# A third pair of inner tiles by seven products in output pairs 3 and 4 of an fp32 encoder's feed-forward block

## The chip, the cores and the metric

One Trainium2 chip, eight cores, one program; each core computes its own 128 of the 1024 tokens (and, for the layers that look back, the 640 tokens of its window). The metric is the device time of the slowest core in microseconds (us).

## The reference, cut to what matters

Two layers of an encoder trunk in fp32, width 1024. The change lies in the feed-forward part of the first layer, which each core computes for its window of 640 tokens:

```
def squared_relu_mlp(h, w1, w2):          # w1: 1024 x 4096, w2: 4096 x 1024
    return jnp.square(jax.nn.relu(h @ w1)) @ w2
...
x = x + squared_relu_mlp(rms_norm(x, ffn_norm[layer]), w_ffn_in[layer], w_ffn_out[layer])
```

## The kernel before

Features lie on the 128 partitions, tokens along the free dimension. The hidden width of 4096 is worked through in four blocks of 1024 (`fb` 0 to 3). A block has a way up (four output pairs `j`, 28 products of twelve matmuls) and a way down: `h @ w2`, whose result is eight tiles of 128 features by 640 tokens, added to the residual `X`. The way down goes by output pairs `i` = 0 to 3 (the title counts them 1 to 4), and its inner dimension is eight tiles, the hidden tiles of this block.

**Seven products.** Two output tiles, two inner tiles and the two halves of the tokens (320 columns each) form a 2 by 2 by 2 block product. In the plain form that is eight products of a 128x128 weight tile with 320 columns; by Strassen's scheme it is seven, M1 to M7, of sums of weight tiles with sums of hidden tiles. In the way down the first `MIXED` = 2 pairs of inner tiles (tiles 0 to 3) go by seven products, the other four tiles plainly (S11, S12, S22, S21). fp32 precision comes from splitting both operands into a rounded high part and a low rest, and from three matmuls per product: high by high, high by low, low by high. An output pair is so 7 x 2 x 3 + 4 x 4 x 3 = 90 matmuls, in eleven steps in the order of `DOWN`: M1, M5, M2, M6, M3, S11, M7, S12, M4, S22, S21. Only in pair 0 does S11 come after M7.

**Items and slots.** Weights for one or two steps form an item; six items an output pair: (M1, M5), (M2, M6), (M3, M7), S1 (for S11 and S12), M4, S2 (for S22 and S21). ScalarE writes an item's high part (`split_item` on ScalarE, L1118, L1131, L1133), VectorE its low part (L1863, L1866) and the weight sums that later items need (L1855; the first one by `first_sum`, L1833). An item needs a slot: high and low parts have 3072 columns each, used as six halves of 512. `places` gives each item the half that comes free first, and ScalarE waits for the step that used it last.

**VectorE's order.** It works through one list written out by hand, in which every instruction waits for its own signals, and everything behind a waiting one waits too. `down_add(fb, i, n, ...)` (L1980) adds a finished step into `X`: n = 0 for M1, 1 for M5, 2 for M6, 3 for S11, 4 for M7, 5 for S12, 6 for S22, 7 for S21. TensorE reuses accumulators, so it waits before M6 for add 0, before M3 for add 1, before M7 for add 2 and before M4 for adds 3 and 4. Between the adds stand the items of the next pair (`x` is the first item of the next pair). In block 0 `scale_pair` (four instructions, L1998) scales the residual before it is added to; in block 3 `next_tile` (L1985) and `next_low` (L1591 and L1601 or L1604) prepare the next layer's input. Sums of hidden tiles for the seven products are made in the way up (`sum_tiles`, `sum_hi`, `sum_lo`). After block 3 TensorE goes on with the unit `U_K1` (L583), for which VectorE's `split(U_K1)` and add 6 must be done.

Weight units (512 KB each) are loaded by SyncE's queue into four landing places (`LAND`), each as the item that read the old contents is ready.

## Time and profile before

| | |
|---|---|
| median of 3 runs | 954.25 us (954.16 to 973.91) |
| the profiled execution | 954.89 us |
| its span (slowest core; cores 952.0 to 953.0) | 953.0 us |
| TensorE busy | 940.1 us (99%) |
| VectorE busy | 710.3 us (75%) |
| ScalarE busy | 505.5 us (53%) |
| mean granted TensorE clock, all cores | 0.998 to 0.999 |

The median stands 0.64 us under the profiled execution, and that execution's time 1.9 us over its own span. All times of the trace are counted from the start of the span.

### The profile page before, as it was taken

What the parts mean: (1) busy time and instruction counts of PE and PEld (TensorE: products, weight loads), DVE (VectorE), ACT (ScalarE), POOL (GpSimd) and SP (SyncE); (2) the same over time, 40 slices, a digit from 0 to 9 for tenths busy, and PEclk for the clock granted to TensorE, in tenths of its full rate; (3) what the DMA queues carried; (4) which work ended last, traced back from release to release, by engine and by line L of the source; (5) the groups of instructions that cost most, each with busy time, mean ns of one, the idle gap of its engine ahead of it and who ended that gap; (6) DMA issues with size and microseconds to landing.
All of it is one profiled execution on the core that took longest, in us unless ns stands there. A gap on an engine that the chain in (4) does not pass through costs nothing.

```text
span 953.0 us, 15487 instructions; the slowest of 8 cores (952.0 to 953.0 us)
## 1 busy us (share of the span) xinstructions
PE 940.1 (99%) x6001; PEld 890.9 (93%) x6001; DVE 710.3 (75%) x1229; ACT 505.5 (53%) x919; POOL 16.0 (2%) x33
## 2 busy tenths in 40 slices
PE   9999999999999999999999999999999999999997
PEld 7799999999999999999999999999988899978885
DVE  5875676766789887797769866989843366689896
ACT  5612333444467633674357534775434455589985
POOL 0100000010000000000000000000000010000000
PEclk9999999999999999999999999999999999999999
DMA  8621111243212222223222321222274164299994
GB/s 253 189 67 45 45 61 52 67 128 116 67 45 90 89 89 67 70 88 110 68 67 96 105 87 48 89 89 89 67 224 141 45 174 172 70 312 312 341 321 166
DMA packets 32520, 114.77 MB, mean 120 GB/s; under 512 B 3920, under 2 KB 5072, under 8 KB 32320
## 3 DMA queue, kind: packets, MB, share of 16 engines
q1 hardware_dynamic: 29808, 103.30, 33.5%
q0 software_dynamic: 2496, 10.47, 3.7%
q8 instruction: 48, 0.79, 0.3%
q14 instruction: 24, 0.20, 0.1%
q10 hardware_dynamic: 144, 0.02, 0.0%
HBM read 113.25 MB, written 0.52 MB: 119 GB/s over the span
## 4 chain that ended last, share of the span: by engine, by line
PE 88%; DVE 6%; ACT 2%; issue 2%; DMA 1%; SPq 1%; DVEq 0%; ACTq 0%
PE PS L758 20%; PE PS L583 19%; PE PS L596 18%; PE PS L790 18%; PE PS L939 5%; PE PS L588 2%; DMA M<-x_in 1%; DVE W_lo L1866 1%; DVE X L1980 1%; DVE R L1604 1%; PE PS L1009 1%; PE PS L996 1%; PE PS L638 1%; DVE raw L1855 1%; PE PS L981 1%
## 5 line engine op out<-in xcount | busy, mean ns | idle before, releaser
L790 PE MATMUL PS<-A_hi,W_hi 128*128 128x320 f32 x384 | 118.8, 309 | 0.4 <-DVE X L1980 0.4
L790 PE MATMUL PS<-A_hi,W_lo 128*128 128x320 f32 x384 | 118.7, 309 | 0.0
L790 PE MATMUL PS<-A_lo,W_hi 128*128 128x320 f32 x384 | 118.4, 308 | 0.0
L1866 DVE TENSOR_TENSOR W_lo<-raw,W_hi 128x512 fp32r<-128x512 f32 (+1 forms) x160 | 84.8, 554 | 16.0 <-ACT W_hi L1133 9.5
L1150 ACT CAST W_hi<-raw 128x1024 fp32r<-128x1024 f32 x51 | 53.3, 1047 | 60.3 <-PE PS L583 29.8
L1588 DVE TENSOR_TENSOR W_lo<-raw,W_hi 128x1024 fp32r<-128x1024 f32 x51 | 62.2, 1221 | 27.5 <-ACT W_hi L1150 26.8
L1980 DVE TENSOR_TENSOR X<-X,PS 128x320 f32<-128x320 f32 x128 | 60.4, 484 | 27.3 <-PE PS L790 26.2
L758 PE MATMUL PS<-G_lo,W_hi 128*128 128x320 f32 x256 | 79.0, 309 | 0.0
L758 PE MATMUL PS<-G_hi,W_hi 128*128 128x320 f32 x256 | 79.0, 309 | 0.0
L758 PE MATMUL PS<-G_hi,W_lo 128*128 128x320 f32 x256 | 78.9, 308 | 0.0
L1118 ACT ACTIVATE W_hi<-raw 128x512 fp32r<-128x512 f32 x96 | 60.1, 633 | 27.1 <-PE PS L790 24.8
L790 PEld LDWEIGHTS PS<-A_hi,W_hi 128*128 128x128 f32 x384 | 72.1, 188 | 0.9 <-DVE X L1980 0.9
L790 PEld LDWEIGHTS PS<-A_lo,W_hi 128*128 128x128 f32 x384 | 72.1, 188 | 0.0
L790 PEld LDWEIGHTS PS<-A_hi,W_lo 128*128 128x128 f32 x384 | 72.1, 188 | 0.0
L1133 ACT ACTIVATE W_hi<-raw 128x256 fp32r<-128x256 f32 x96 | 38.2, 414 | 58.7 <-DVE raw L1855 44.5
L583 PE MATMUL PS<-G_hi,W_hi 128*128 128x320 f32 (+1 forms) x272 | 63.8, 316 | 0.0
L583 PE MATMUL PS<-G_hi,W_lo 128*128 128x320 f32 (+1 forms) x272 | 62.2, 309 | 0.0
L583 PE MATMUL PS<-G_lo,W_hi 128*128 128x320 f32 (+1 forms) x272 | 62.1, 309 | 0.0
L758 PE MATMUL PS<-T_hi,W_hi 128*128 128x320 f32 x192 | 59.5, 310 | 0.0
L758 PE MATMUL PS<-T_lo,W_hi 128*128 128x320 f32 x192 | 59.3, 309 | 0.0
L758 PE MATMUL PS<-T_hi,W_lo 128*128 128x320 f32 x192 | 59.3, 309 | 0.0
L596 PE MATMUL PS<-W_hi,G_hi 128*128 128x512 f32 x136 | 53.8, 396 | 0.0
(334 smaller groups left out, 2477.4 us busy)
## 6 DMA issues: line engine op xcount, KB each, us to landing
raw<-weights SPq DMA_DIRECT2D x129, 512.0 KB, 3.7
X<-weights SPq DMA_DIRECT2D x24, 512.0 KB, 11.6
in_g<-weights SPq DMA_DIRECT2D x16, 512.0 KB, 11.3
spare<-weights SPq DMA_DIRECT2D x9, 512.0 KB, 12.2
M<-weights SPq DMA_DIRECT2D x9, 512.0 KB, 11.7
M<-bias_in POOLq DMA_DIRECT2D x13, 320.0 KB, 10.3
X<-x_in SPq DMA_DIRECT2D x8, 320.0 KB, 9.3
X<-x_in POOLq DMA_DIRECT2D x8, 320.0 KB, 9.2
```

The lines of the kernel that those rows point to most:

```text
L583: last = pe.matmul(PS[:, pair_of(c) + half, 0:width], w[:, P * k:P * (k + 1)], x[:, k, first + width * half:first + width * (half + 1)], s ...
L588: last = pe.matmul(PS[:, 4 + c % 2, 0:PRE], w[:, P * k:P * (k + 1)], x[:, k, :], start=(n == 0 and i == 0), stop=(n == KT - 1 and i == 2))
L596: last = pe.matmul(to, x, w_part(u, w)[:, cols], start=start and i == 0, stop=stop and i == 2)
L758: last = pe.matmul(up_ps(j, bank), item_w(x, w)[:, P * m:P * (m + 1)], b, start=start and m == 0 and i == 0, stop=(m == PAIRS_FB - 1 and i ...
L790: last = pe.matmul(down_ps(i, bank), down_w(fb, i, name, w)[:, P * m:P * (m + 1)], b, start=start and m == 0 and p == 0, stop=(m == len(ti ...
L939: last = pe.matmul(PS[:, half, 0:HW], w[:, P * k:P * (k + 1)], x[:, k, HALO + HW * half:HALO + HW * (half + 1)], start=(k == 0 and i == 0) ...
L1118: act.activation(blocks4(item_w(x, 0)), product_raw(fb, j, name), ACT.Copy, scale=-1.0 if name in MINUS else 1.0).then_inc(up_hi, 1)
L1133: last = act.activation(blocks4(down_w(fb, i, name, 0)[:, 0:P * MIXED]), down_raw(fb, i, name), ACT.Copy, scale=-1.0 if name in MINUS_DOWN ...
L1150: act.copy(w_part(u, 0), landed_at(u)).then_inc(w_hi, 1)
L1588: dve.tensor_tensor(w_part(u, 1), landed_at(u), w_part(u, 0).bitcast(F32), ALU.subtract).then_inc(w_lo, 1)
L1866: last = dve.tensor_tensor(lo, of(name), hi, ALU.subtract)
L1980: dve.tensor_tensor(quarter(k, half), quarter(k, half), down_ps(i, bank), sign).then_inc(down_read, 1)
```

## The change

In output pairs 2 and 3 (the title's 3 and 4) of every block a third pair of inner tiles (tiles 4 and 5) goes by seven products too. Such a pair has nine items, one for each step except that S1 and S2 still serve two, each in a cell of 384 columns: the 3072 columns are then eight cells instead of six halves, and `places` looks for the aligned place whose latest user comes free first. The operand sums of the third inner pair (`late_part`, `late_part_hi`, `late_part_lo`: four sums, four high and four low parts) are made in output pair 1, the last low part in pair 2, in the space of the hidden tiles that are no longer needed. Further, VectorE's list is rearranged: `scale_pair(0)` after product M2 of the last up pair instead of after M3 (ScalarE's two scale rows after M6 instead of M7), the other `scale_pair` after add 4 instead of after add 6, in pair 0 `tile_lo`, two splits and add 4 before item `x`, `next_tile` of the odd tile at the start of the next pair, `next_low` behind item `x`. The squares of the next layer's norm go to another scratch place (`SQ2`).

The diff, without the lines that only rename indices (`ITEMS * fb` to `UP_AT[fb]` and the like):

```diff
@@ -94,6 +94,8 @@
 SUMS = ("M5", "M7", "M6", "M3")
 MINUS = ("M6", "M7", "M4")
 MINUS_DOWN = ("M1",)
+LATE_OF = ("M5", "M6", "M7", "M4")
+LATE_HI_AT = (1, 5, 7, 10)
 HALF_SLOTS = 2 * SLOTS
 EARLY = HALF_SLOTS - 1
 
@@ -113,19 +115,61 @@
 
 MIXED = 2
 DOWN = ("M1", "M5", "M2", "M6", "M3", "S11", "M7", "S12", "M4", "S22", "S21")
-DOWN_ITEMS = (("M1", "M5"), ("M2", "M6"), ("M3", "M7"), ("S1",), ("M4",), ("S2",))
-DOWN_STEP_ITEM = {"M1": 0, "M5": 0, "M2": 1, "M6": 1, "M3": 2, "M7": 2, "S11": 3, "S12": 3, "M4": 4, "S22": 5, "S21": 5}
+LATE_FROM = {0: 2, 1: 2, 2: 2, 3: 2}
 DOWN_FIRST = ("M1", "M5", "M2", "M6", "M3", "M7", "S11", "S12", "M4", "S22", "S21")
-DOWN_LAST = ("M5", "M6", "M7", "S12", "M4", "S21")
-DOWN_AHEAD = {1: 0, 3: 1, 6: 2, 7: 3, 8: 4, 10: 5}
+TWO_MIXED = (("M1", "M5"), ("M2", "M6"), ("M3", "M7"), ("S1",), ("M4",), ("S2",))
+THREE_MIXED = (("M1",), ("M5",), ("M2",), ("M6",), ("M3",), ("S1",), ("M7",), ("M4",), ("S2",))
+CELL = P * (MIXED + 1)
+AHEAD_OF_TWO = {1: (0,), 3: (1,), 6: (2,), 7: (3,), 8: (4,), 10: (5,)}
+TWO_AHEAD_OF_THREE = {1: (0,), 3: (1,), 5: (2,), 7: (3,), 8: (4,), 9: (5,), 10: (6,)}
+THREE_AHEAD_OF_THREE = {2: (0,), 3: (1,), 4: (2,), 5: (3,), 7: (4,), 8: (5,), 9: (6,)}
+THREE_AHEAD_OF_UP = {2: (0,), 4: (1,), 6: (2,), 7: (3,), 8: (4,), 10: (5,)}
 READS = 8
 STEPS = PRODUCTS + PAIRS_FB * len(DOWN)
-ITEMS = PRODUCTS + PAIRS_FB * len(DOWN_ITEMS)
...
+def mixed_in(fb, i):
+    return MIXED + (0 < LATE_FROM.get(fb, PAIRS_FB) <= i < PAIRS_FB)
+def down_items(fb, i):
+    return THREE_MIXED if mixed_in(fb, i) > MIXED else TWO_MIXED
+def sums_ahead(fb, m):
+    return 3 * (MIXED * fb + m) + len(LATE_OF) * sum(before in LATE_FROM for before in range(fb))
+def down_ahead(fb, i):
+    if mixed_in(fb, i) == MIXED:
+        return TWO_AHEAD_OF_THREE if mixed_in(fb, i + 1) > MIXED else AHEAD_OF_TWO
+    return THREE_AHEAD_OF_UP if i == PAIRS_FB - 1 else THREE_AHEAD_OF_THREE
+UP_AT, DOWN_AT, WHERE = [], {}, []
+for _fb in range(FB):
+    UP_AT.append(len(WHERE))
+    WHERE += [(_fb, None, _n) for _n in range(PRODUCTS)]
+    for _i in range(PAIRS_FB):
+        DOWN_AT[_fb, _i] = len(WHERE)
+        WHERE += [(_fb, _i, _c) for _c in range(len(down_items(_fb, _i)))]
+    DOWN_AT[_fb, PAIRS_FB] = len(WHERE)
+N_ITEMS = len(WHERE)
...
-                slots = [(-1, 2 * place + half, before) for place, before, _ in free for half in (0, 1)]
-                for x in range(ITEMS * FB):
-                    _, slot, before = slots.pop(0)
-                    items.append((slot, before))
-                    slots = sorted(slots + [(last_step(x), slot, ("step", last_step(x)))], key=lambda of: of[0])
-                ends = sorted((max(step for step, slot, _ in slots if slot // 2 == place), place) for place in range(first))
+                held = [(-1, n, D * place + BANK * half, BANK, before)
+                        for n, (place, before, _) in enumerate(free) for half in (0, 1)]
+                for x in range(N_ITEMS):
+                    size, choices = item_size(x), []
+                    for at in range(0, D * first - size + 1, size):
+                        over = [h for h in held if h[2] < at + size and at < h[2] + h[3]]
+                        choices.append((max(h[0] for h in over), min(h[1] for h in over), at, over))
+                    _, _, at, over = min(choices, key=lambda of: of[:3])
+                    latest = max(over, key=lambda h: h[0])
+                    items.append((at, latest[4]))
+                    step = last_step(x)
+                    held = [h for h in held if not (at <= h[2] and h[2] + h[3] <= at + size)]
+                    held.append((step, first + x, at, size, ("step", step)))
+                ends = sorted((max(h[0] for h in held if h[2] < D * (place + 1) and D * place < h[2] + h[3]), place)
+                              for place in range(first))
...
+        late_hi_of, late_lo_of = ([alias(f"late_{name}{n}", [P, HW], F32R, m_at + 4 * (c_at + HW * at))[:, :]
+                                   for n, at in enumerate(order)] for name, order in (("hi", (2, 6, 0, 5)), ("lo", (3, 7, 1, 4))))
+        late_raw = (h_diff, h_diff, c1[0][:, HW:WIN], c2[0][:, 0:HW])
...
+            def hidden_diff(m):
+                return (late_hi_of[0], late_lo_of[0]) if m == MIXED else hidden_right(2 * m)
             def hidden_sum(n, m):
+                if m == MIXED:
+                    return late_hi_of[n + 1], late_lo_of[n + 1]
                 return TH_hi[:, n, m, :], TH_lo[:, n, m, :]
...
+                    if m == MIXED and name in LATE_OF and i == LATE_FROM[fb]:
+                        pe.wait_ge(h_sum_ready, sums_ahead(fb, MIXED) + LATE_OF.index(name) + 1)
...
+            def late_part_hi(fb, n):
+                seq = sums_ahead(fb, MIXED)
+                act.wait_ge(t_made, 3 * PAIRS_FB + seq + n + 1)
+                if n < 2:
+                    act.wait_ge(a_ready, KT * fb + KT - 1 + n)
+                if n == 3:
+                    act.wait_ge(h_sum_ready, seq + 3)
+                act.copy(late_hi_of[n], late_raw[n]).then_inc(t_hi, 1)
...
-                    if fb == 0 and i == AT[3, "M7"]:
+                    if fb == 0 and i == AT[3, "M6"]:
                         act.wait_ge(spread_done, 3)
                         for half in (0, 1):
                             act.activation(scale_rows[half], PSf[:, HW * half:HW * (half + 1)],
...
-                        if n in DOWN_AHEAD:
-                            x = down_item(fb, i + 1, DOWN_AHEAD[n])
-                            if x < ITEMS * FB:
+                        if n == 0 and mixed_in(fb, i) > MIXED:
+                            split_item(down_item(fb, i, 7))
+                            split_item(down_item(fb, i, 8))
+                        for c in down_ahead(fb, i).get(n, ()):
+                            x = down_item(fb, i + 1, c)
+                            if x < N_ITEMS:
                                 split_item(x)
                             elif n in (8, 10):
                                 split(U_K1 + (n == 10))
-                        if fb == FB - 1 and n == 1 and i:
...
+            def late_part(fb, n):
+                seq = sums_ahead(fb, MIXED)
+                if n == 0:
+                    dve.wait_ge(t_hi, 3 * PAIRS_FB + seq - 2)
+                    dve.wait_ge(t_made, 3 * PAIRS_FB + seq)
+                    dve.wait_ge(h_sum_ready, seq - 2)
+                    dve.tensor_tensor(h_diff, c1[0][:, 0:HW], c1[0][:, HW:WIN], ALU.subtract).then_inc(t_made, 1)
+                elif n == 1:
+                    dve.wait_ge(h_sum_ready, seq + 1)
+                    dve.tensor_tensor(h_diff, h_diff, c2[0][:, HW:WIN], ALU.add).then_inc(t_made, 1)
+                elif n == 2:
+                    dve.wait_ge(t_made, 3 * PAIRS_FB + seq + 1)
+                    dve.tensor_tensor(late_raw[2], late_raw[2], c2[0][:, HW:WIN], ALU.subtract).then_inc(t_made, 1)
+                else:
+                    dve.wait_ge(t_made, 3 * PAIRS_FB + seq + 2)
+                    dve.tensor_tensor(late_raw[3], late_raw[3], h_diff, ALU.subtract).then_inc(t_made, 1)
+            def late_part_lo(fb, n):
+                dve.wait_ge(t_hi, 3 * PAIRS_FB + sums_ahead(fb, MIXED) + n + 1)
+                dve.tensor_tensor(late_lo_of[n], late_raw[n], late_hi_of[n].bitcast(F32),
+                                  ALU.subtract).then_inc(h_sum_ready, 1)
...
-                    if fb == 0 and (j, name) == (3, "M3"):
+                    if fb == 0 and (j, name) == (3, "M2"):
                         scale_pair(0)
                 for i in range(PAIRS_FB):
                     a, b = 2 * i, 2 * i + 1
                     x = down_item(fb, i + 1, 0)
                     final = fb == FB - 1
+                    three, more = mixed_in(fb, i) > MIXED, x < N_ITEMS
+                    into_three = i + 1 < PAIRS_FB and mixed_in(fb, i + 1) > MIXED
+                    turn = i + 1 == LATE_FROM.get(fb)
                     down_add(fb, i, 0, a, 0, 0, ALU.subtract, "M1")
-                    if i:
-                        split_item(x - 1)
-                        if x < ITEMS * FB:
-                            first_sum(x)
+                    if three:
+                        split_item(x - 2)
+                    elif more and i:
+                        first_sum(x)
                     down_add(fb, i, 1, b, 1, 2, ALU.subtract, "M5")
+                    if i == LATE_FROM.get(fb):
+                        late_part_lo(fb, 3)
                     if i == 0:
                         first_sum(x)
                         tile_lo(fb, KT - 2)
                     if final and i:
-                        next_low(2 * i - 2)
+                        next_tile(2 * i - 1)
+                    if i:
+                        split_item(x - 1)
+                    if three and more:
+                        first_sum(x)
                     down_add(fb, i, 2, a, 1, 0, ALU.subtract, "M6")
                     if i == 0:
                         tile_lo(fb, KT - 1)
-                        down_add(fb, i, 4, b, 1, 0, ALU.add, "M7")
                         split_item(x - 2)
                         split_item(x - 1)
+                        down_add(fb, i, 4, b, 1, 0, ALU.add, "M7")
+                    if more:
+                        split_item(x)
+                    if i == 0:
                         down_add(fb, i, 3, a, 0, 1, ALU.add, "S11")
-                    if x < ITEMS * FB:
-                        split_item(x)
-                    if x < ITEMS * FB and i:
+                    if turn:
+                        late_part(fb, 0)
+                    if final and i:
+                        next_low(2 * i - 2)
+                    if more:
                         split_item(x + 1)
                     if i:
                         down_add(fb, i, 3, a, 0, 1, ALU.add, "S11")
                         down_add(fb, i, 4, b, 1, 0, ALU.add, "M7")
-                    else:
-                        split_item(x + 1)
+                    if turn:
+                        late_part_lo(fb, 0)
+                        late_part(fb, 1)
                     if final and i:
                         next_low(2 * i - 1)
-                    if x < ITEMS * FB:
+                    if fb == 0 and i + 1 < PAIRS_FB:
+                        scale_pair(i + 1)
+                    if more:
                         split_item(x + 2)
+                    if three and into_three:
+                        split_item(x + 3)
                     down_add(fb, i, 5, a, 1, 2, ALU.add, "S12")
                     if final:
                         next_tile(a)
-                    if x < ITEMS * FB:
+                    if turn:
+                        late_part_lo(fb, 1)
+                        split_item(x + 3)
+                        late_part(fb, 2)
+                    elif three and into_three:
+                        split_item(x + 4)
+                    elif more:
                         split_item(x + 3)
                         split_item(x + 4)
                     else:
                         split(U_K1)
                     down_add(fb, i, 6, b, 1, 3, ALU.add, "S22")
-                    if fb == 0 and i + 1 < PAIRS_FB:
-                        scale_pair(i + 1)
+                    if turn:
+                        split_item(x + 4)
+                        late_part_lo(fb, 2)
+                    elif three and into_three:
+                        split_item(x + 5)
                     down_add(fb, i, 7, b, 0, 0, ALU.add, "S21")
-                    if final:
+                    if turn:
+                        late_part(fb, 3)
+                        split_item(x + 5)
+                    if into_three:
+                        split_item(x + 6)
+                    if not more:
                         next_tile(b)
-                    if x >= ITEMS * FB:
                         split(U_K1 + 1)
             next_low(KT - 2)
             next_low(KT - 1)
```

## Rows read from the trace of the kernel before

**Rows 1.** The profile's page, part 1: busy time and share of each engine.
```profile
PE 940.1 (99%) x6001; PEld 890.9 (93%) x6001; DVE 710.3 (75%) x1229; ACT 505.5 (53%) x919; POOL 16.0 (2%) x33
```
**Rows 2.** Stretches: from:to and length, busy per engine, clock, DMA share, GB/s.
```profile
320.36:376.30 55.94, 53.84 (x364) 52.94 (x363) 46.11 (x104) 20.90 (x44) 0.00 (x0) 1.00 0.24 79
425.54:478.27 52.73, 52.73 (x362) 52.73 (x362) 39.39 (x87) 20.31 (x42) 0.00 (x0) 1.00 0.28 84
629.48:684.90 55.42, 54.17 (x365) 53.24 (x364) 48.44 (x99) 28.33 (x53) 0.00 (x0) 1.00 0.25 80
...
438.70:451.90 13.20, 13.20 (x93) 13.20 (x91) 9.79 (x24) 4.06 (x9) 0.00 (x0) 1.00 0.40 118
```
**Rows 3.** Waits of TensorE: us in total, times, longest.
```profile
PE PS L790 <- DVE X L1980: 3.4, 6, 1.2
```
**Rows 4.** The chain in order of time: start, length, what.
```profile
376.30 49.23 PE PS L758 x336
425.54 52.74 PE PS L790 x360
```
**Rows 5.** TensorE in order of time: start, length, what [idle before, releaser].
```profile
318.59 0.31 PE L758 MATMUL PS<-T_hi,W_hi 128*128 128x320 f32 x1
...
324.37 0.42 PE L790 MATMUL PS<-TH_hi,W_hi 128*128 128x320 f32 x1 [1.21 <-DVE X L1980]
...
338.65 0.41 PE L790 MATMUL PS<-TH_hi,W_hi 128*128 128x320 f32 x1 [0.71 <-DVE X L1980]
...
339.99 0.42 PE L790 MATMUL PS<-A_hi,W_hi 128*128 128x320 f32 x1 [0.18 <-DVE X L1980]
...
684.33 0.46 PE L583 MATMUL PS<-G_hi,W_hi 128*128 128x320 f32 x2
```
**Rows 6.** VectorE in order of time, around the start of block 0's way down.
```profile
315.28 0.49 DVE L2011 TENSOR_TENSOR M<-M,PS 128x320 f32<-128x320 f32 x1 [1.24 <-PE PS L758]
...
317.88 0.48 DVE L2017 TENSOR_TENSOR M<-M,PS 128x320 f32<-128x320 f32 x1
...
320.82 0.76 DVE L1866 TENSOR_TENSOR W_lo<-raw,W_hi 128x256 fp32r<-128x256 f32 x2
321.49 0.48 DVE L1998 TENSOR_TENSOR X<-X,R 128x320 f32<-128x320 f32 x1
...
323.22 0.69 DVE L1866 TENSOR_TENSOR W_lo<-raw,W_hi 128x512 fp32r<-128x512 f32 x1
323.83 0.88 DVE L1980 TENSOR_TENSOR X<-X,PS 128x320 f32<-128x320 f32 x2
```
**Rows 7.** VectorE's instructions by form: busy, mean ns | idle before.
```profile
L1980 DVE TENSOR_TENSOR X<-X,PS 128x320 f32<-128x320 f32 x128 | 60.4, 484 | 27.3 <-PE PS L790 26.2
L1866 DVE TENSOR_TENSOR W_lo<-raw,W_hi 128x512 fp32r<-128x512 f32 x80 | 55.0, 687 | 6.2 <-ACT W_hi L1118 5.2 <-ACT W_hi L1131 1.0
...
L1866 DVE TENSOR_TENSOR W_lo<-raw,W_hi 128x256 fp32r<-128x256 f32 x80 | 31.1, 422 | 9.8 <-ACT W_hi L1133 9.5
```
**Rows 8.** ScalarE in the last output pair of block 1, which starts at 465.10.
```profile
468.65 0.63 ACT L1118 ACTIVATE W_hi<-spare 128x512 fp32r<-128x512 f32 x1 [1.13 <-PE PS L790]
```
**Rows 9.** VectorE in the same output pair.
```profile
469.06 0.68 DVE L1866 TENSOR_TENSOR W_lo<-raw,W_hi 128x512 fp32r<-128x512 f32 x1
469.66 0.68 DVE L1855 TENSOR_TENSOR raw<-raw 128x512 f32<-128x512 f32 x1
...
470.99 0.68 DVE L1866 TENSOR_TENSOR W_lo<-spare,W_hi 128x512 fp32r<-128x512 f32 x1
471.59 1.07 DVE L1980 TENSOR_TENSOR X<-X,PS 128x320 f32<-128x320 f32 x2
```
**Rows 10.** VectorE in the last output pair of block 3.
```profile
673.99 0.88 DVE L1591 SCALAR_TENSOR_TENSOR G_lo<-X,gains,G_hi 128x640 fp32r<-128x640 f32 x1
674.78 0.82 DVE L1604 TENSOR_TENSOR M<-M 128x640 f32<-128x640 f32 x1
...
681.58 1.22 DVE L1588 TENSOR_TENSOR W_lo<-raw,W_hi 128x1024 fp32r<-128x1024 f32 x1
```

116 lines of the change are left out of this document (62 added, 54 removed).

## The prediction

> **What bounds the kernel now.** I read the shares of the engines first: TensorE is busy 99% of the span, VectorE 75%, ScalarE 53% [rows 1]. A busy TensorE says only that matmuls overlap, so the next view is the chain in order of time. There a whole way down of block 1 is one unbroken run of 360 matmuls in 52.74 us, and a way up one of 336 in 49.23 [rows 4]: one matmul each 0.1465 us, whatever the record's own length of 0.31 us [rows 5]. That pitch prices a matmul taken away. Then the waits: TensorE lacks something in the way down only six times, always VectorE's add [rows 3]. They lie in blocks 0 and 3. By stretches, block 0's way down takes 55.94 us, 3.20 more than 52.74; block 3's goes from 629.48 [rows 2] to the first matmul behind it at 684.33 [rows 5], 54.85 us, 2.11 more. In block 1 VectorE is busy 39.4 of 52.7 us, in block 0 46.1 and in block 3 48.4 [rows 2]. So TensorE bounds blocks 1 and 2 with a quarter of VectorE free, while blocks 0 and 3 are already near VectorE's bound. The question is who is late where the change puts work.
>
> **Matmuls taken away.** A pair had 7 x 2 x 3 + 4 x 4 x 3 = 90, it gets 7 x 3 x 3 + 4 x 2 x 3 = 87. Three fewer, two pairs, four blocks: 24 x 0.1465 = 3.5 us, 0.88 a block. This is on the path wherever VectorE keeps up. A changed pair lasts 12.75 us, an unchanged one 13.19.
>
> **VectorE's price list.** Two adds of 0.484 us take 0.88 together, two low parts of 0.42 take 0.76 [rows 6, 7]: an instruction costs its length less 0.08. So 256 columns cost 0.34, 320 cost 0.40, 512 cost 0.60 (469.06 to 469.66 in [rows 9]). 384 columns don't occur in these forms; between the 256 and 512 rows lies 0.55 long, 0.47 in cost, which I take. 640 columns cost 0.74 and 0.80 [rows 10], the K1 unit 1.14 (1.22 long). The overlap of 0.08 is weighed against the Trainium skill ("VectorE: DVE Perf Modes", The DRAIN you can't avoid): it says that the next VectorE operation doesn't start until the pipe is empty. These rows show a start 0.08 us ahead of the recorded end; by the page's reading each instruction would cost its full length, some 2.4 us more over the 30 instructions of a pair. That is the rival below that ends slower.
>
> **VectorE's added work.** In a changed pair's items: seven low parts and four sums grow by 0.13 each (+1.43), S1 and S2 shrink by 0.26 each: +0.91. The late operand parts: eight of 0.40 = 3.2, seven of them during pair 1. A block gets 2 x 0.91 + 3.2 = 5.0 us more, and pair 1, now 9.8 us busy of 13.2 [rows 2], comes to 9.8 + 2.8 + 1.0 = 13.6. By itself pair 1 is therefore overfull.
>
> **Blocks 1 and 2, pair 1 and 2.** I walked through the list from the pair's start. With every wait in it, VectorE finishes pair 1's list 2.3 us into pair 2, and add 0 ends at 2.8. TensorE wants it before M6 at 27 x 0.1465 = 3.96. Nothing is late; pair 2 has 10.4 us of work in 12.75, so the lag is gone by its M5. ScalarE is busy 4 us of 13 there [rows 2] and its four added parts (about 0.45 each) cost nothing, except that the M5 item's high part queues behind the first of them, 0.5 us, contained in the 2.3. Loads: the places come free one item later, a pair and more before use; nothing.
>
> **The seam to the next block.** In the last pair of a block VectorE's list has item `x + 1` (the next block's M5) ahead of adds 3 and 4, and M4 waits for add 4. Before, that item's half came free after the pair's M6, at 3.52: ScalarE starts its high part at 468.65, 0.04 after M6's last matmul [rows 8], and VectorE takes it without a wait [rows 9]. Now the halves must be cut from cells. I worked the table of places through. Next block's first item takes columns 1024 to 1535 (cells of M5 and M2, free at 3.96). For the second, columns 2560 to 3071 are the best, cut from cells 6 and 7. In the last pairs of blocks 0 and 2 cell 7 holds M7 (until 8.79), and every other half is later; in block 1 the two cells hold M3 and M6 (until 6.59), which is early enough. So in blocks 0 and 2: M7 ends 8.79, signal 0.04, high part 0.63, signal 0.03, low part 0.60, add 3 0.40, add 4 0.48, signal 0.06 = 11.03, where M4 was due at 66 x 0.1465 = 9.67. TensorE stands 1.36 us, and the first matmul after a stop takes 0.42 in place of 0.31 [rows 5]: 1.47. Twice: 2.9 us of the 3.5 are given back.
>
> **Block 0, the moved scaling.** Four instructions and their closing wait take 321.49 to 323.22 = 1.73 us [rows 6]. At the new place VectorE is not idle: since 315.28 it has no gap. So the add of M7 moves from 317.88 to 319.61 and ends 320.09, while TensorE wants it for M4 at 318.59 [rows 5]: a new stop of 1.56 + 0.11. The old one before M6 (324.37, due 320.36 + 18 x 0.1465 = 323.00) goes. Way down starts at 322.03, M6 at 324.67: 0.3 later than before, less the restarts that it saves, +0.2. The other two stops of block 0 (338.65 and 339.99) came from `scale_pair(1)` standing late in the list; walked through, add 0 of pair 1 now ends 0.6 us before M6 wants it, and of pair 2 0.7 before. Of the 3.20 lost, 3.20 - 1.48 = 1.7 vanish. Block 0: -0.88 - 1.7 + 0.2 + 1.47 = -0.9 us.
>
> **Block 3.** Pairs 1 and 2 had VectorE full already and get late parts and `next_tile`, `next_low` (1.54 each, the first 1.20). Pair 1, from its start: add 0 can begin at 1.79; then 0.40 + 0.47 + 0.40 + 0.74 + 0.60 + 0.40 + 1.50 (item M1 with two sums) + 0.40 (late) + 1.20 + 0.47 + 0.40 + 0.48 gives 9.25, M4 due 8.79: stop 0.5 + 0.1. The rest of the list, 9.5 us with 0.6 of waiting for M3's high part behind ScalarE's late part, ends 18.65, and add 0 of pair 2 at 19.2, where M6 was due at 17.8: stop 1.4 + 0.1. From there 7.7 us to the end of add 4 at 26.7, M4 due 25.0: 1.7 + 0.1. Pair 3 is in time up to add 4 (waits for M7 end); then `next_low(5)` 1.54, add 5 0.40, `next_tile` 0.86, the K1 unit 1.14 and add 6 0.54 follow, 43.6, and TensorE, done at 42.65, starts K1 1.0 + 0.1 late. Sum of stops 5.0 in place of 2.1, less 0.88: +2.0 us.
>
> **Sum.** Block 0 -0.9, block 1 -0.9, block 2 -0.88 + 1.47 = +0.6, block 3 +2.0: +0.8 us. Against the profiled execution (954.89, of which 953.0 span) 955.7; the median stands 0.64 lower, so 955.1.
>
> **Rivals.** (A) Every new wait is hidden but that of the moved scaling: VectorE's order was fitted better than my walk sees, and block 3 keeps its 2.1. Then -3.5 - 1.7 + 0.2 = -5.0, 949.2. For it: ScalarE and VectorE have room in blocks 1 and 2. Against: the seam follows from the table of places, not from a duration. (B) The seam costs 2.9, but block 3 only its old 2.1: 952.2. For it: block 3's walk adds up forty small costs. (C) Slower: an instruction costs VectorE up to its full length. In pair 1 that is 2.4 us more; lag into pair 2 4.7 instead of 2.3, and add 0 misses M6 from a lag of 3.4 on. About 1.2 us in each of blocks 1 and 2, 1.5 in block 0, 2 to 3 in block 3: +7, 962. Against it: the 0.88 for two. (D) The clock: it stands at 1.00 (the 2.4 GHz level) through a stretch with a stop of 1.21 us [rows 2, 5], and the new stops are 1.4 to 1.7, four close together in block 3. Were pairs 1 to 3 there at the 1.2 GHz level, up to twice 0.1465 a matmul, at most 39 us. The Trainium skill ("TensorE: Matmul & The Clock Gate", A second HAM failure mode) tells of a kernel in which frequent short idles between groups of matmuls make the clock swing; no stretch of this trace shows it. (E) That the matmuls aren't fewer can be ruled out from the diff but for a few lines of indices; no chance given.
>
> **How the numbers follow.** My sum 0.53, B 0.2, A 0.13, C 0.12, D 0.02. The sum by itself, with 384 columns at 0.34 or 0.60 instead of 0.47 (22 such instructions a block, of which only those in late stretches count, 1 to 2 us in all), is 953 to 958. The range takes in A at its lower end and reaches part of the way to C: 949 to 959. A measurement of this kernel can tell about 2%, 19 us, from no change; only D and a failed step of its kind get beyond: slower 0.02, faster 0.01, within 0.97.
>
> **What would show it.** 24 fewer matmuls of L790's successor; in blocks 0 and 2 a stop of about 1.4 us before M4 of the last pair and none in block 1; a stop of 1.5 us inside the last up pair of block 0 and none at pair 1 of its way down; block 1's way down 51.9 us; three stops in pairs 1 and 2 of block 3 and a late K1. If pairs 1 and 2 of blocks 1 and 2 show stops, C holds; if block 3's stops are under 2.5 us in sum, B. The forecast is wrong if VectorE's order hides the seam, or if a wait that I took for satisfied isn't.

## The result and the profile after

The changed kernel takes 959.04 us (median of 5 runs, 958.88 to 959.9) against 954.38 for the kernel before beside it: ratio 1.0049, 95% interval 1.0037 to 1.0062, so 0.5% slower. The forecast was 955.1, range 949 to 959. The profiled execution took 958.88 us with a span of 957.1 on core 3; the other cores lie from 955.1 to 956.7. All medians here are over all executions and all ratios over the undisturbed ones, since in a few executions the cores of one die ran at a lower clock and took some per cent longer.

The page's part 1 answers to [rows 1]: 24 matmuls fewer, 1.5 us less TensorE, 16 us more VectorE.
```profile
PE 938.6 (98%) x5977; PEld 888.8 (93%) x5977; DVE 726.3 (76%) x1261; ACT 511.8 (53%) x935; POOL 16.0 (2%) x33
```
Then the four ways down, blocks 0 to 3, cut at their own first matmul and at the next stage's (core 3; length, then busy per engine, clock, DMA share, GB/s).
```profile
321.26:375.55 54.29, 52.53 (x357) 51.98 (x356) 47.06 (x106) 21.24 (x45) 0.00 (x0) 1.00 0.25 78
424.78:476.69 51.91, 51.91 (x357) 51.91 (x356) 42.70 (x94) 21.71 (x45) 0.00 (x0) 1.00 0.27 82
525.92:579.42 53.50, 52.13 (x357) 51.87 (x355) 42.60 (x94) 21.59 (x45) 0.00 (x0) 1.00 0.26 79
628.65:688.43 59.78, 54.85 (x357) 53.39 (x355) 53.24 (x108) 30.30 (x57) 0.00 (x0) 0.97 0.22 71
```
The reader is to see three things. Block 1 gets its 0.8 us. Blocks 0 and 2 are each over 1.5 us longer than block 1. In block 3 VectorE is busy 53.24 us where TensorE's 354 matmuls, at 0.1465 us, need 51.9: VectorE is the longer one there, and the clock is not 1.00 throughout. Against [rows 2], VectorE is up by about 5 us in block 3 and 3 in block 1.

In the rows to come L822, L860 and L647 are TensorE's L758, L790 and L583 of before; L2088, L2106, L1950 are `down_add`, `scale_pair` and the low parts (L1980, L1998, L1866 of before).

The waits of TensorE answer to [rows 3] (total, times, longest), and behind them the nine stops that the view marks, from the last up pair of block 0 to K1, in order of time, answer to [rows 5].
```profile
PE PS L860 <- DVE X L2088: 7.1, 7, 1.9
PE PS L822 <- DVE M L2125: 1.4, 1, 1.4
PE PS L647 <- DVE X L2088: 0.9, 1, 0.9
```
```profile
319.40 0.41 PE L822 MATMUL PS<-T_hi,W_hi 128*128 128x320 f32 x1 [1.40 <-DVE M L2125]
352.19 0.42 PE L860 MATMUL PS<-TH_hi,W_hi 128*128 128x320 f32 x1 [0.41 <-DVE X L2088]
372.36 0.42 PE L860 MATMUL PS<-TH_hi,W_hi 128*128 128x320 f32 x1 [1.36 <-DVE X L2088]
576.22 0.42 PE L860 MATMUL PS<-TH_hi,W_hi 128*128 128x320 f32 x1 [1.37 <-DVE X L2088]
651.28 0.42 PE L860 MATMUL PS<-TH_hi,W_hi 128*128 128x320 f32 x1 [0.48 <-DVE X L2088]
661.12 0.41 PE L860 MATMUL PS<-TH_hi,W_hi 128*128 128x320 f32 x1 [1.20 <-DVE X L2088]
663.17 0.42 PE L860 MATMUL PS<-A_hi,W_hi 128*128 128x320 f32 x1 [0.47 <-DVE X L2088]
669.83 0.41 PE L860 MATMUL PS<-TH_hi,W_hi 128*128 128x320 f32 x1 [1.85 <-DVE X L2088]
688.43 0.41 PE L647 MATMUL PS<-G_hi,W_hi 128*128 128x320 f32 x1 [0.92 <-DVE X L2088]
```
In words: M4 of the last up pair; M6 of output pair 2 in block 0; M4 of the last pair of block 0 and of block 2; in block 3 M4 of pair 1, M6, M3 and M4 of pair 2, and K1. A stop costs about 0.27 us more than its idle number. Block 2 shows it: 53.50 - 354 x 0.1465 = 1.64 for an idle number of 1.37. The first matmul behind takes 0.11 longer, and the idle time is counted from the end of a record 0.31 long, while matmuls that don't stop follow every 0.1465. The view marks idle time only above 0.15 us; a shorter stop shows only as two starts further apart than 0.1465.

**The seam.** ScalarE, then VectorE in the last pair of block 0, to be read against [rows 8] and [rows 9]: ScalarE's high part waits for TensorE's M7, whose last record ends at 370.12; what VectorE took without a wait now waits 1.78 us for that high part, and adds 3 and 4 stand behind it.
```profile
370.15 0.63 ACT L1187 ACTIVATE W_hi<-spare 128x512 fp32r<-128x512 f32 x1 [4.23 <-PE PS L860]
```
```profile
370.82 0.69 DVE L1950 TENSOR_TENSOR W_lo<-spare,W_hi 128x512 fp32r<-128x512 f32 x1 [1.78 <-ACT W_hi L1187]
371.43 0.88 DVE L2088 TENSOR_TENSOR X<-X,PS 128x320 f32<-128x320 f32 x2
```
**The moved scaling.** Its four instructions are packed between a low part and the add of M7 (L2125), with no gap, as in [rows 6] but 4 us earlier.
```profile
317.13 0.49 DVE L2106 TENSOR_TENSOR X<-X,R 128x320 f32<-128x320 f32 x1
...
318.33 0.48 DVE L2106 TENSOR_TENSOR X<-X,T 128x320 f32<-128x320 f32 x1
318.85 0.49 DVE L2125 TENSOR_TENSOR M<-M,PS 128x320 f32<-128x320 f32 x1
```
**ScalarE's queue.** ScalarE at the end of pair 1 of block 3, then VectorE there: M4's high part, the L1202 line, stands behind the fourth late part and the two instructions of `next_tile(2)`. VectorE waits 1.10 us for it, and behind VectorE M3 of pair 2.
```profile
659.89 0.46 ACT L1401 CAST late_hi<-M 128x320 fp32r<-128x320 f32 x1 [1.10 <-DVE M L2071]
660.26 0.82 ACT L1406 ACTIVATE G_hi<-X,gains 128x640 fp32r<-128x640 f32 x1
660.99 0.73 ACT L1224 ACTIVATE M<-X 128x640 f32<-128x640 f32 x1
661.62 0.51 ACT L1202 ACTIVATE W_hi<-raw 128x384 fp32r<-128x384 f32 x1
```
```profile
341.60 0.56 DVE L1950 TENSOR_TENSOR W_lo<-spare,W_hi 128x384 fp32r<-128x384 f32 x1 [0.95 <-ACT W_hi L1202]
...
662.16 0.56 DVE L1950 TENSOR_TENSOR W_lo<-raw,W_hi 128x384 fp32r<-128x384 f32 x1 [1.10 <-ACT W_hi L1202]
662.64 0.48 DVE L2088 TENSOR_TENSOR X<-X,PS 128x320 f32<-128x320 f32 x1
```
**The clock.** Behind the last of the stops in block 3, cores 3 and 1 in the same stretch (the number ahead of the DMA share is the granted clock):
```profile
669.80:676.00 6.20, 6.17 (x31) 6.17 (x32) 6.17 (x12) 3.12 (x6) 0.00 (x0) 0.72 0.00 0
```
```profile
669.80:676.00 6.20, 6.20 (x44) 6.20 (x44) 6.17 (x14) 3.41 (x7) 0.00 (x0) 1.00 0.06 12
```
31 matmuls against 44. Core 3 goes from one every 0.15 us to one every 0.27 at 671.14, the lower of the two levels, 1.2 GHz:
```profile
670.82 0.31 PE L860 MATMUL PS<-late_hi,W_hi 128*128 128x320 f32 x1
...
671.40 0.47 PE L860 MATMUL PS<-A_hi,W_hi 128*128 128x320 f32 x1
671.67 0.47 PE L860 MATMUL PS<-A_lo,W_hi 128*128 128x320 f32 x1
```
Core 0 shows 0.72 too, the other six 1.00. Block 3's way down takes 59.78 us on core 3 and, with the same stops, 58.25 on core 1:
```profile
628.18:686.43 58.25, 53.30 (x356) 51.86 (x355) 53.06 (x108) 30.20 (x57) 0.00 (x0) 1.00 0.23 73
```
So the fall costs 1.5 us, though K1 waits for VectorE behind it: that stop has 0.92 idle on both cores. VectorE's adds in pair 3 follow TensorE's products, and on core 3 it is VectorE that waits for the late ones. The same add on core 3 and on core 1:
```profile
680.03 0.49 DVE L2088 TENSOR_TENSOR X<-X,PS 128x320 f32<-128x320 f32 x1 [1.08 <-PE PS L860]
```
```profile
678.03 0.49 DVE L2088 TENSOR_TENSOR X<-X,PS 128x320 f32<-128x320 f32 x1
```
In the five executions the median core has a span of 955.5 to 955.9, and in each one to three cores are 1.2 us or more above that. The slowest core counts, so this extra is in every time. That it is the clock is read in the profiled execution alone; of the other four only the spans and mean clocks are known.

### The profile page after: what moved, and what is told of

Its sections match the earlier page's. It is cut to its first block, busy times and chain, and to the rows that moved or that the text cites. A ratio compares the mean times of both kernels' runs of the same rounds, so it can differ in the third digit from the quotient of the medians.

```text
span 957.1 us, 15529 instructions; the slowest of 8 cores (955.1 to 957.1 us)
## 1 busy us (share of the span) xinstructions
PE 938.6 (98%) x5977; PEld 888.8 (93%) x5977; DVE 726.3 (76%) x1261; ACT 511.8 (53%) x935; POOL 16.0 (2%) x33
## 4 chain that ended last, share of the span: by engine, by line
PE 88%; DVE 6%; ACT 2%; issue 2%; DMA 1%; SPq 0%; DVEq 0%; ACTq 0%
PE PS L660 21%; PE PS L822 20%; PE PS L647 18%; PE PS L860 15%; PE PS L1008 5%; PE PS L652 2%; DVE X L2088 1%; DVE W_lo L1950 1%; PE PS L1078 1%; PE PS L1065 1%; DMA X<-x_in 1%; PE PS L702 1%; DVE raw L1939 1%; PE PS L1050 1%; DVE X L2106 0%
## 5 line engine op out<-in xcount | busy, mean ns | idle before, releaser
L860 PE MATMUL PS<-A_hi,W_hi 128*128 128x320 f32 x344 | 107.1, 311 | 0.5 <-DVE X L2088 0.5
L860 PE MATMUL PS<-A_hi,W_lo 128*128 128x320 f32 x344 | 106.9, 311 | 0.0
L860 PE MATMUL PS<-A_lo,W_hi 128*128 128x320 f32 x344 | 106.7, 310 | 0.0
L1950 DVE TENSOR_TENSOR W_lo<-raw,W_hi 128x512 fp32r<-128x512 f32 (+2 forms) x160 | 86.7, 558 | 16.1 <-ACT W_hi L1187 9.8
L822 PE MATMUL PS<-G_lo,W_hi 128*128 128x320 f32 x256 | 79.0, 309 | 0.0
L822 PE MATMUL PS<-G_hi,W_hi 128*128 128x320 f32 x256 | 79.0, 308 | 0.0
L822 PE MATMUL PS<-G_hi,W_lo 128*128 128x320 f32 x256 | 78.9, 308 | 0.0
L2088 DVE TENSOR_TENSOR X<-X,PS 128x320 f32<-128x320 f32 x128 | 59.7, 481 | 12.6 <-PE PS L860 12.3
L1202 ACT ACTIVATE W_hi<-raw 128x256 fp32r<-128x256 f32 (+1 forms) x96 | 43.9, 467 | 46.2 <-DVE raw L1939 39.1
L860 PEld LDWEIGHTS PS<-A_hi,W_hi 128*128 128x128 f32 x344 | 65.2, 190 | 0.7 <-DVE X L2088 0.7
L860 PEld LDWEIGHTS PS<-A_lo,W_hi 128*128 128x128 f32 x344 | 65.2, 190 | 0.0
L860 PEld LDWEIGHTS PS<-A_hi,W_lo 128*128 128x128 f32 x344 | 65.1, 189 | 0.0
L647 PE MATMUL PS<-G_hi,W_hi 128*128 128x320 f32 (+1 forms) x272 | 63.9, 316 | 0.9 <-DVE X L2088 0.9
L647 PE MATMUL PS<-G_hi,W_lo 128*128 128x320 f32 (+1 forms) x272 | 62.2, 309 | 0.0
L647 PE MATMUL PS<-G_lo,W_hi 128*128 128x320 f32 (+1 forms) x272 | 62.1, 309 | 0.0
L822 PE MATMUL PS<-T_hi,W_hi 128*128 128x320 f32 x192 | 59.6, 310 | 1.4 <-DVE M L2125 1.4
L822 PE MATMUL PS<-T_lo,W_hi 128*128 128x320 f32 x192 | 59.3, 309 | 0.0
L822 PE MATMUL PS<-T_hi,W_lo 128*128 128x320 f32 x192 | 59.3, 309 | 0.0
```

Source lines behind the costliest of these rows:

```text
L647: last = pe.matmul(PS[:, pair_of(c) + half, 0:width], w[:, P * k:P * (k + 1)], x[:, k, first + width * half:first + width * (half + 1)], s ...
L822: last = pe.matmul(up_ps(j, bank), item_w(x, w)[:, P * m:P * (m + 1)], b, start=start and m == 0 and i == 0, stop=(m == PAIRS_FB - 1 and i ...
L860: last = pe.matmul(down_ps(i, bank), down_w(fb, i, name, w)[:, P * m:P * (m + 1)], b, start=start and m == 0 and p == 0, stop=(m == len(ti ...
L1202: last = act.activation(blocks4(down_w(fb, i, name, 0)[:, 0:P * mixed]), down_raw(fb, i, name), ACT.Copy, scale=-1.0 if name in MINUS_DOWN ...
L1950: last = dve.tensor_tensor(lo, of(name), hi, ALU.subtract)
L2088: dve.tensor_tensor(quarter(k, half), quarter(k, half), down_ps(i, bank), sign).then_inc(down_read, 1)
```

## The experiments

Each ran on 8 cores beside the kernel before. All lengths below are of five stages, cut at their first matmul: the last up pair of block 0 (every other way up takes 49.23 us on the cores shown) and the four ways down. "Sum" is from the start of that up pair to K1, the three other ways up included.

```
kernel                        core  up pair  block 0  block 1  block 2  block 3   sum
before                          3    12.41    55.78    52.73    52.74    55.01   376.4
changed                         3    14.06    54.29    51.91    53.50    59.78   381.2
changed                         1    14.06    54.27    51.84    53.48    58.25   379.6
order alone                     0    14.06    52.75    52.73    52.74    53.87   373.9
block 3 as before               0    14.07    54.23    51.85    53.49    53.87   375.2
seam cured                      0    14.07    52.66    51.91    51.85    58.29   376.5
seam cured                      1    14.06    52.57    51.84    51.85    59.78   377.8
blocks 1, 2, seam cured         0    14.07    52.76    51.90    51.90    53.86   372.2
scaling put back                0    12.40    55.83    51.84    53.48    58.28   379.5
scaling in idle time            6    13.15    52.75    52.03    52.03    53.88   371.5
blocks 0, 1, 2                  1    13.27    52.56    51.84    51.85    53.87   371.1
from the second pair            0    13.15    52.75    53.38    53.42    53.89   374.3
ScalarE's order                 3    14.06    51.95    51.85    51.86    56.43   373.8
scaling split                   0    12.62    53.28    52.02    52.03    53.83   371.5
blocks 0, 1, 2, mended          3    12.63    52.46    51.85    51.84    53.83   370.3
all blocks, mended              0    12.63    52.45    51.91    51.84    56.42   373.0
```

The first four kernels of the text below ran on another chip, on which every kernel, the one before too (968.63 us there), took longer: the granted clock stood at 0.81 in stretches, on cores 0 and 1 only behind 859 us of the span, on cores 4 to 7 from 319 us on. So of these four the stages of cores 0 and 1 are compared, and their times and ratios decide little. The others ran on two more chips.

**The order alone**: no pair has a third pair of inner tiles, the new order of VectorE's list stays.
```diff
-LATE_FROM = {0: 2, 1: 2, 2: 2, 3: 2}
+LATE_FROM = {}
```


> Only VectorE's new order and the moved scaling, no output pair with a third pair of inner tiles (90 matmuls in every output pair). Theory S (the time is made by single stops of TensorE, each with its place): block 0 loses the two stops at the start of its second output pair (about -1.7 us) and trades the stop before M6 for one before the last M4 of the way up (+0.2), block 3 keeps about its old 2.1 us of stops; so 952.9 us against 954.4 of the kernel before. Rival L (the reordering itself costs, whatever is in it): 954.4 or more.

965.47 us, ratio to before 0.9957 (0.9937 to 0.9977). Two marked stops are left: 1.40 at the moved scaling, 0.43 in block 3, where the start of M4 of pair 2 is late by another 0.27 without a mark. Block 0 is down to 52.75. Its stop before M6 of the first pair went with `scale_pair(0)`, which costs 1.65 in the up pair instead; the two of [rows 5] at 338.65 and 339.99 went with the rest of the order, and which of its moves does it isn't separated. Block 3 gains 1.1, which neither the prediction nor the expectation had. The order alone is worth 2.5 us of the stretch. Hence the third pair of inner tiles costs 5.7 us of it on core 1 (379.6 - 373.9), with 3.5 us of matmuls taken out.

**Block 3 as before.**
```diff
+LATE_FROM = {0: 2, 1: 2, 2: 2}
```


> The third pair of inner tiles stays out of block 3 alone. Theory S: block 3's way down falls from 59.6 us to about 54.5 (it was 54.9 before), the stops in its second and third output pair shrink to the old ones, the granted clock stays at 1.00 on all cores around 670 us; in all about 954.2 us, 4.8 less than the full change. Rival L (VectorE's added load costs wherever it stands, block 3 only a quarter of it): 957.8 us. Rival K (the drop of the clock on some cores is chance and not tied to block 3's stops): the slowest core still shows it, 956 us.

967.73 us, 0.9983 (0.9956 to 1.0011); the clock is 1.00 on every core from 645 to 680 us. Block 3 takes 53.87 in place of 58.25 to 59.78: the third pair of inner tiles costs 4.4 us there at full clock and 5.9 where it falls. The two stops at the seams are as before, 1.36 and 1.37.

**The seam cured**, in all four blocks: in the last pair adds 3 and 4 stand ahead of item `x + 1`.
```diff
-                    if more:
+                    seam = i == PAIRS_FB - 1 and three and more
+                    if more and not seam:
                         split_item(x + 1)
...
+                    if seam:
+                        split_item(x + 1)
```


> The full change, but in the last output pair of blocks 0 to 2 VectorE makes adds 3 and 4 before the next block's second item instead of behind it. Theory S: the two stops before M4 of the last pair of blocks 0 and 2 (1.36 and 1.37 us idle, some 1.6 with the restart) vanish and nothing else changes: 3.3 us less, 955.8 us. Rival L (VectorE is the bound, a stop removed comes back at the next place): one microsecond less at most, 958 us, with a new stop in the first products of the next way up.

968.98 us, 0.9999 (0.9977 to 1.0021). Both seam stops are gone, blocks 0 and 2 are each 1.6 us shorter, and nothing comes in their place. Block 3's stops haven't changed. Here cores 1, 4 and 5 show the clock's fall; core 1, from 665 us:
```profile
665.00:672.00 7.00, 5.72 (x28) 5.72 (x29) 6.97 (x15) 2.79 (x6) 0.00 (x0) 0.76 0.00 0
```
Core 0 of the same run stands at 1.00 there and ends block 3 in 58.29 us against 59.78: again 1.5 us.

**Blocks 1 and 2 alone, seam cured.**

> The third pair of inner tiles in blocks 1 and 2 only, with the seam cured as in the run above. Theory S: blocks 1 and 2 save 0.88 us each without a stop, block 0 has only the new order (-1.5), block 3 its old stops: 954.4 - 1.8 - 1.5 = 951.1 us. Rival L: the added work shows in blocks 1 and 2 as well, 953 us or more.

963.82 us, 0.9958 (0.9934 to 0.9982), the best of these four by stretch, 372.2. In these two blocks VectorE's added work is free: no stop.

**The scaling put back**, otherwise the whole change.
```diff
-                    if fb == 0 and (j, name) == (3, "M2"):
+                    if fb == 0 and (j, name) == (3, "M3"):
                         scale_pair(0)
```


> The full change with the first scaling (VectorE's four instructions and ScalarE's two scale rows) at its old place, behind product M3 of the last up pair; the seam not cured. Theory S (single stops): the stop of 1.4 us before M4 of that pair goes, the one of 1.2 us before M6 of block 0's first output pair comes back, all others stay; 0.2 us less than the full change between the last up pair of block 0 and the unit behind block 3. Rival P (the new place is simply too early and the old one was free in this order): 1.6 us less.

958.98 us, 1.0044 (1.0030 to 1.0057), the same as the changed kernel. The stop of 1.40 goes, and the old one of 1.21 before M6 of the way down comes back, as in [rows 5]. Up pair and block 0 together are 68.2 against 68.3. In the profiled execution, 957.41 us, one core's clock fell. It is core 6, here by stretches from 660 us:
```profile
660.00:664.00 4.00, 2.54 (x13) 2.28 (x14) 2.90 (x7) 2.73 (x6) 0.00 (x0) 0.90 0.43 131
664.00:667.00 3.00, 3.00 (x14) 3.00 (x13) 2.97 (x8) 1.97 (x4) 0.00 (x0) 0.56 0.34 94
667.00:670.00 3.00, 2.54 (x18) 2.28 (x17) 3.00 (x6) 0.73 (x2) 0.00 (x0) 1.00 0.20 81
```
The fall came one stop earlier, ahead of M4 of pair 2 instead of behind it. Its stop there is 0.46 in place of 1.85:
```profile
669.71 0.42 PE L860 MATMUL PS<-TH_hi,W_hi 128*128 128x320 f32 x1 [0.46 <-DVE X L2088]
```
TensorE, slowed, used up time in which it would have waited for VectorE; its stretch to K1 is 379.6 us, core 0's 379.5, and the span is 955.5, as that of the others. So a fall costs nothing where TensorE would have waited anyway for work of VectorE that is already late, and 1.5 us where VectorE's next adds wait for TensorE's products.

**The scaling in idle time**: as blocks 1 and 2 alone, with `scale_pair(0)` after product M6 of the last up pair and ScalarE's rows after M5.
```diff
-                    if fb == 0 and (j, name) == (3, "M2"):
+                    if fb == 0 and (j, name) == (3, "M6"):
```


> As the kernel with the third pair in blocks 1 and 2 and the seam cured, but the first scaling stands one product earlier still, where VectorE has 1.25 us without work (before the add of M2 in the last up pair; ScalarE's scale rows two products earlier). Theory S: both stops, that before M4 (1.4) and that before M6 (1.2), are gone, 1.6 us less than that kernel: 370.5 us from the last up pair of block 0 to the unit behind block 3, where it took 372.1, and the full change 379.4. Rival L (VectorE is the bound over the whole stretch): the time comes back as a stop before M6, 372 us.

949.46 us, 0.9943 (0.9929 to 0.9958). The stop before M4 shrinks from 1.40 to 0.49, and the one before the way down's M6 stays away: 0.7 to 0.8 us of the stretch where the theory had 1.6. It had the stop before M4 gone altogether.

**Block 0 added to it.**
```diff
-LATE_FROM = {1: 2, 2: 2}
+LATE_FROM = {0: 2, 1: 2, 2: 2}
```


> As the run above with the third pair in block 0 too. Theory S: six matmuls fewer (0.88 us), against the stop before M6 of block 0's third output pair (0.4 idle, 0.7 with the restart): 0.2 us less than the run above, 370.3 us for the same stretch. Rival L: block 0 with its scaling is full, 0.5 to 1 us more than the run above.

949.53 us, 0.9946 (0.9931 to 0.9961): six matmuls fewer, 0.88 us, and a time that can't be told from the last. The stop of 0.42 before M6 of pair 2 in block 0 is back, and takes 0.7 of the 0.88.

**From the second pair on**, in blocks 1 and 2: three output pairs instead of two.
```diff
-LATE_FROM = {1: 2, 2: 2}
+LATE_FROM = {1: 1, 2: 1}
```


> As the run with the scaling in idle time, but in blocks 1 and 2 the third pair goes by seven products from the second output pair on, so the late operand sums fall into the first. VectorE has 10.7 us of work there and gets 3.8 more in 13.2 us. Theory S: its waits in that pair swallow about 1.5 us of this, it enters the second pair some 3.0 us late and add 0 ends 3.5 us in, before M6 wants it at 3.96: no stop, six matmuls fewer, 0.9 us less: 369.6 us for the stretch. Rival L: an overfull pair costs its excess of 1.3 us in each of the two blocks, 1.7 us more than the run with the scaling in idle time.

952.42 us, 0.9978 (0.9968 to 0.9987), 3 us slower than with two: the theory missed, and the rival's 1.3 us a block came (53.4 against 52.03). The late parts and the larger items now fall on the pair that has the sums of the way up still to finish:
```profile
441.08 0.42 PE L860 MATMUL PS<-TH_hi,W_hi 128*128 128x320 f32 x1 [1.56 <-DVE X L2088]
543.69 0.41 PE L860 MATMUL PS<-TH_hi,W_hi 128*128 128x320 f32 x1 [1.56 <-DVE X L2088]
```
Blocks 1 and 2 take 53.4 each. Free time a pair later doesn't make up for an overfull pair.

**ScalarE's order**: the whole change with the seam cured, late high parts placed later, M4's high part ahead of the fourth.
```diff
-LATE_HI_AT = (1, 5, 7, 10)
+LATE_HI_AT = (3, 5, 8, 10)
...
                         if n == 0 and mixed_in(fb, i) > MIXED:
-                            split_item(down_item(fb, i, 7))
+                            if i != LATE_FROM[fb]:
+                                split_item(down_item(fb, i, 7))
                             split_item(down_item(fb, i, 8))
...
+                        if i + 1 == LATE_FROM.get(fb) and n == 10:
+                            split_item(down_item(fb, i + 1, 7))
```


> The whole change in all four blocks, with the seam's order mended as in the earlier experiment, and ScalarE's queue rearranged: the first and third late high part stand later in output pair 1 (steps 3 and 8 in place of 1 and 7), and M4's high part for pair 2 stands ahead of the fourth late part and of next_tile(2). Theory (VectorE reached pair 2 late because it stood waiting for high parts that ScalarE held behind late parts): VectorE's wait of 0.95 us ahead of M5's low part shrinks to under 0.5, the one of 1.10 us ahead of M4's low part in block 3 goes; with them the stop of 0.41 before M6 in block 0's pair 2 and the one of 0.47 before M3 in block 3's pair 2, and the stop before that pair's M4 (1.85) shrinks by about 0.4. Compared with the kernel with the seam mended alone, the stretch from the last up pair of block 0 to K1 is 1.8 to 2.0 us shorter. With fewer stops close together the clock of every core stands at 1.00 through 665 to 680 us if crowded stops bring it down. Rival (VectorE is simply full in block 3, and a wait taken away at one place comes back at the next): stops of block 3 keep their sum of 5.0 us or lose under 0.5, and the stretch is shorter by less than 0.8 us. Time by the theory about 953 to 955 us, by the rival 955 to 957.

952.20 us, 0.9973 (0.9962 to 0.9983). VectorE's waits of 0.95, 0.56 and 1.10 us are gone, with them the stops before M6 in block 0 and before M3 in block 3. Four stops are left in block 3:
```profile
647.62 0.42 PE L860 MATMUL PS<-TH_hi,W_hi 128*128 128x320 f32 x1 [0.49 <-DVE X L2091]
656.82 0.42 PE L860 MATMUL PS<-TH_hi,W_hi 128*128 128x320 f32 x1 [0.56 <-DVE X L2091]
664.34 0.41 PE L860 MATMUL PS<-TH_hi,W_hi 128*128 128x320 f32 x1 [1.55 <-DVE X L2091]
681.41 0.57 PE L647 MATMUL PS<-G_hi,W_hi 128*128 128x320 f32 x2 [0.92 <-DVE X L2091]
```
Against the seam cured alone, core at full clock: 376.5 to 373.8, 2.6 us, more than the 1.8 to 2.0 expected. All cores show 1.00 from 645 to 680 us in the profile. In 2 of 7 executions a core was 1.2 us or more above the median core; with the whole change it was 5 of 5. Such cores are no sure sign of the clock, as they come without the change too: in 5 of 27 undisturbed executions of the kernel before on the two later chips. And with the scaling put back, whose block 3 is the changed kernel's, it was only 2 of 5. The rival, that each wait comes back at the next place, is out.

**The scaling split**: three instructions in the idle time, the fourth behind the add of M7.
```diff
-                    if fb == 0 and (j, name) == (3, "M6"):
-                        scale_pair(0)
+                    if fb == 0 and (j, name) == (3, "M6"):
+                        scale_first(range(3))
+                    if fb == 0 and (j, name) == (3, "M7"):
+                        scale_first(range(3, 4))
```


> Third pair of inner tiles in blocks 1 and 2 alone, seam mended, as in the fastest kernel so far (949.46 us), with the first scaling of the residual split: three of its four instructions in VectorE's idle time before the sum of M6 of the last up pair's tile, the fourth behind the add of M7. Theory (the 0.49 us stop before M4 is the fourth instruction, 0.40, plus its closing wait): that stop goes, a stop of at most 0.1 us appears before M6 of the way down's first pair; 0.65 us gained, 948.8 us. Rival (the accumulator's readers are late by another cause, or the fourth instruction now holds add 0 back by its full length): a new stop of 0.4 us or more before M6, no gain beyond 0.2 us, 949.3 to 949.6.

950.07 us, 0.9953 (0.9939 to 0.9967): my theory missed, the rival holds in its main point, though its 949.3 to 949.6 us was too low as well. The stop before M4 is gone (up pair 12.62, from 13.15), and the same 0.53 us come back in block 0 (53.28, from 52.75), too short for a mark: 0.34 before M6 and 0.20 before M3, against a pitch of 0.1465.
```profile
323.03 0.31 PE L860 MATMUL PS<-A_hi,W_lo 128*128 128x320 f32 x1
323.41 0.41 PE L860 MATMUL PS<-TH_hi,W_hi 128*128 128x320 f32 x1
323.66 0.31 PE L860 MATMUL PS<-TH_lo,W_hi 128*128 128x320 f32 x1
```
VectorE works from 313.72 to 325.3 us with no gap over 0.06, so an instruction moved inside that stretch exchanges one stop for another.

**Blocks 0, 1 and 2, mended**: the last kernel with block 0, and ScalarE's order.

> As the kernel with the split scaling, and the third pair of inner tiles in block 0 too, with ScalarE's queue rearranged as in the experiment on ScalarE's order. Theory: block 0's stop of 0.42 us before M6 of pair 2 goes with VectorE's wait for ScalarE, so block 0 gives its six matmuls, 0.88 us less about 0.2 for what the late parts push aside: 948.0 to 948.2 us. Rival (block 0 is at VectorE's bound: its scaling and the late parts together fill pair 1): the stop stays or moves to M3 or M4 of pair 2 and block 0 gains nothing, 948.7 to 949.0 us.

948.71 us, 0.9936 (0.9923 to 0.9949), the fastest of all, 6.2 us below the kernel before beside it. One marked stop is left, 0.42 in block 3; block 0 still loses the unmarked 0.34 and 0.20 of the last kernel. The stop before M6 of pair 2 is gone, and the stretch is 1.15 us shorter than the last kernel's, of which block 0 gives 0.82. So the theory holds in its mechanism, while the time is the rival's, 0.5 us above the theory's: the last kernel, from which it was reckoned, was itself slower than expected. The other 0.35, 0.18 each in blocks 1 and 2 (52.02 to 51.85), I can't explain. Most of it is a difference between cores of one execution: with blocks 1 and 2 alone, in the scaling in idle time and the scaling split, some show 51.90 and others 52.03, while with the change in block 0 all show 51.84 to 51.91.

**All four blocks, mended.**

> As the one before, and block 3 too: the given change in all four blocks with all three mendings (seam, scaling, ScalarE's order). Theory (block 3's VectorE is full before the change already, so that late parts there cost more than six matmuls give back): four stops of about 4.0 us in sum in block 3 against 0.4 without, 2 to 3 us slower than the kernel with blocks 0 to 2, 950 to 951 us if the clock stays at 1.00, up to 2 us more on cores whose clock falls. Rival (the loss in block 3 came only from ScalarE's order and the clock): block 3 ends no later than without the third pair of inner tiles, 947.3 to 948.3 us.

951.69 us, 0.9966 (0.9953 to 0.9979): 3.0 us slower than with three blocks, block 3 alone 2.6 (56.42 against 53.83), with four stops of 0.48, 0.55, 1.54 and 0.92 and every core's clock at 1.00. So the given kernel's loss in block 3 has three parts against the order alone (53.87): 2.5 us that stay with the better of the two orders of ScalarE's queue that ran, put down to VectorE's work (no run takes that work away and keeps the matmuls), 1.9 from ScalarE's order (58.29 to 56.43), and 1.5 from the clock.

## Why the prediction was wrong, step by step

The time missed the top of the range by 0.04 us, and the sum by 3.9. The stages of before and after, core 3, show where.

- **Where a stage starts: wrong by one matmul.** The prediction took its starts from the chain [rows 4], whose piece begins with the second matmul of the stage. The last pair of block 1 in the kernel before starts not at 465.10 but here:
```profile
464.93 0.31 PE L790 MATMUL PS<-A_hi,W_hi 128*128 128x320 f32 x1
```
  So in [rows 8] M6 came free 0.16 later after its pair's start than the 3.52 of the walk: its last record, 0.31 long, runs 0.16 past the pitch. For the same reason blocks 0 and 3 had lost 3.04 and 2.26 us (55.78 and 55.00), not 3.20 and 2.11.

- **Matmuls, -3.5 us: right.** 24 fewer; block 1 went from 52.73 to 51.91.
- **384 columns at 0.47: right.** Such rows of the changed kernel start 0.47 apart and are 0.55 long, so the next one starts 0.08 us ahead of the recorded end, as in the kernel before:
```profile
671.23 0.55 DVE L1950 TENSOR_TENSOR W_lo<-raw,W_hi 128x384 fp32r<-128x384 f32 x1
671.70 0.55 DVE L1939 TENSOR_TENSOR raw<-raw 128x384 f32<-128x384 f32 x1
```
  The rival that each instruction costs its full length (C) is out. The Trainium skill ("VectorE: DVE Perf Modes", The DRAIN you can't avoid) has this as well: an operation that is not held starts earlier. The prediction weighed that section without this exception; the 0.08 agrees with it.
- **VectorE's added work, 5.0 us a block: a little too high.** The lengths of all its instructions, each less 0.08, add up to 18.3 us more than before, 4.6 a block. Busy time went up by only 16.0, 4.0 a block, since it counts an overlap once and there are fewer gaps now.
- **The seam: right in mechanism and place**, 1.36 and 1.37 idle in blocks 0 and 2 and nothing in block 1. The cost was 1.63 each, not 1.47: the walk's 1.36 was how late M4 starts, and that was 1.52, the 0.16 of the first point. That the idle number is 1.36 too is chance: it is counted from the end of a record.
- **The moved scaling: right.** 1.65 us in the up pair (12.41 to 14.06) where 1.67 stood; this walk went from VectorE's row at 315.28 to the row of M4's first matmul, and no start of a stage stood in it.
- **Block 0, -0.9: wrong, +0.2 came** (up pair +1.65, way down -1.49). The failed step is "add 0 of pair 2 now ends 0.7 before M6": it came late, with 0.41 idle and a cost of 0.68. My walk for blocks 1 and 2 had the wait for M5's high part at 0.5, and the one for M3's only in block 3. They were 0.95 and 0.56, and block 0 has the scaling beside them. With ScalarE's order changed the stop is gone and block 0 is 0.7 shorter, which is most of the 1.1; the seam's 0.16 and the 0.16 of block 0's old loss are the rest.
- **Block 2, +0.6: +0.76 came**, the two seam figures above.
- **Block 3, +2.0: wrong, and the largest part of the miss: +4.8 on core 3, +3.2 on core 1.** The stops at pair 1's M4, pair 2's M6 and M4 and K1 are where they were foretold, with 0.48, 1.20, 1.85 and 0.92 idle. What failed is the step "From there 7.7 us to the end of add 4", which took 8.7 (661.07 to 669.78): it took ScalarE's high parts as waiting for nothing but the one late part. M4's stands behind the fourth late part and `next_tile(2)`, VectorE waits 1.10, and M3 stops for 0.47 + 0.27 that the sum didn't have. The rest of the 1.2 at full clock is smaller: M4 of pair 2 cost 2.13 where 1.8 stood, M4 of pair 1 0.75 where 0.6 stood, and 0.14 were lost behind M3 without a mark; less the 0.15 by which block 3's old loss had been taken too low.
- **The clock (D), 1.5 us at a chance of 0.02: this carried the time out of the range.** I had priced it as a fall through three whole pairs, up to 39 us, and given that a chance; what came is a fall for 3.4 us behind the fourth stop of a cluster, on cores 0 and 3. The kernel before shows 1.00 with a stop of 1.21 by itself. In the changed kernel four stops lie within 19 us. Without a loss to the clock an execution takes 957.4 us, as the profiled one with the scaling put back shows (the stretch is the same to 0.1 us), inside the range; so at full clock the sum would still have been some 2 us too low. The Trainium skill ("TensorE: Matmul & The Clock Gate", A second HAM failure mode) tells of a kernel whose clock swings between its levels as short idles come often, and here the runs point the same way: 2 of 8 and 3 of 8 cores fell with five stops in block 3, 1 of 8 in another execution of that block, none in the profiles with four shorter ones or with one marked stop. That the number of stops is the cause, and not their length or place, isn't shown; no run changed one of these by itself. With the scaling put back the fall came after three stops, ahead of the fourth.
- **A and B are out**: the seam isn't hidden, and block 3 doesn't keep its old 2.1.
- Two more terms cancel, which is chance: the changed kernel's median lies 0.16 above its profiled execution where the kernel before's lay 0.64 below it, and its way in (up to the last up pair) was 0.75 us shorter, which the change doesn't touch.

## What to carry to other kernels

Where a list is walked, walk the other engine's queue with it: a high part stood behind a late part and two instructions that had nothing to do with it, and another order of that queue (three moves in one run) gave back 1.9 us in block 3. Taking 0.88 us of matmuls from a block pays only as long as the helping engine's added work fits under what is left (42.7 us busy of 51.9 in block 1, 53.2 of 51.9 in block 3), and it has to fit pair by pair. A list of marked stops isn't the whole loss: 0.54 us of block 0 stood in gaps below the mark, so the length of a stage is to be held against its matmuls times the pitch. Where the slowest core sets the time, several stops close together need a term of their own, though their part in the clock's fall isn't shown here: a core whose clock falls behind the last of them has little left to hide it.

## What the hardware showed that I had not expected

The granted clock fell to its lower level on some cores of a chip and not on others, in the same stretch of the same program (0.72 on cores 0 and 3, 1.00 on the rest), for 3.4 us, and came back by itself with matmuls running. Ahead of a wait for VectorE that was late anyway such a fall was free (core 6 above: idle 0.46 in place of 1.85); where VectorE's next adds waited for TensorE it cost 1.5 us, and the wait behind them stayed as it was (0.92).
